# RWKV finishing stage: an earlier GpSimd sum, the square of deviations on ScalarE, its sum placed behind the product with v

**Profiler page.** How to read it: one execution, slowest core, us unless ns; L and a number is a source line. 1 busy time by engine, 2 the same in 40 slices (tenths; PEclk the granted TensorE clock), 3 DMA queues, 4 the chain that set the end, 5 groups by cost and what they waited for, 6 DMA issues and landing times. The chain is left out here.

```text
span 2048.3 us, 48154 instructions
## 1 busy us (share of the span) xinstructions
PE 1858.0 (91%) x20004; PEld 1755.1 (86%) x20004; DVE 1048.8 (51%) x1964; ACT 604.5 (30%) x1362; POOL 738.7 (36%) x522
## 2 busy tenths in 40 slices
PE   6989997789974899999966998999999999999997
PEld 5979996579963787888845998999999999999997
DVE  7218535877247666667576245343434343434344
ACT  6311133332244555555423222020202020101122
POOL 3223242434332233223343513434343444343433
PEclk8999998899987999999967999999999999999998
DMA  9741012211300000000022201111111111111113
GB/s 366 237 146 42 23 42 80 67 35 42 99 18 5 7 4 4 4 4 3 4 83 103 62 11 37 47 37 46 38 51 33 51 31 51 32 50 36 46 37 118
DMA packets 145950, 114.23 MB, mean 56 GB/s; under 512 B 13018, under 2 KB 130289, under 8 KB 145021
## 3 DMA queue, kind: packets, MB, share of 16 engines
q1 hardware_dynamic: 145536, 111.79, 17.5%
q10 hardware_dynamic: 253, 0.08, 0.0%
HBM read 99.01 MB, written 12.84 MB: 55 GB/s over the span
## 5 line engine op out<-in xcount | busy, mean ns | idle before, releaser
L502 PE MATMUL bank<-YT_r,Z_r 128*128 128x384 f32 x2304 | 402.6, 335 | 3.2 <-DVE YT_r L2993 3.2
L502 PEld LDWEIGHTS bank<-YT_r,Z_r 128*128 128x128 f32 x2304 | 398.9, 188 | 5.9 <-issue 5.0
L2648 DVE SCALAR_TENSOR_TENSOR XT<-bank,MOD,XT 128x384 f32 (+5 forms) x288 | 142.3, 515 | 320.9 <-PE bank L502 318.5
L502 PE MATMUL bank<-HT_r,W_r 128*128 128x384 f32 x1296 | 258.2, 341 | 4.4 <-PEq L111 4.4
L502 PEld LDWEIGHTS bank<-HT_r,W_r 128*128 128x128 f32 x1296 | 230.8, 190 | 6.0 <-issue 5.4
L2949 ACT ACTIVATE PAD<-PAD,up_bias 128x384 f32<-128x384 f32 (+2 forms) x128 | 65.2, 533 | 554.5 <-DVE PAD L2987 554.5
L480 POOL TENSOR_TENSOR Z_r<-Z,ones 128x512 fp32r<-128x512 f32 x64 | 87.8, 1372 | 297.6 <-DMA Z<-in_mlp_w 297.6
L480 POOL TENSOR_TENSOR W_r<-Z,ones 128x1024 fp32r<-128x1024 f32 x32 | 78.2, 2444 | 197.3 <-DMA Z<-in_mlp_w 197.1
L502 PE MATMUL bank<-Z_r,W_r 128*128 128x388 f32 (+1 forms) x720 | 139.8, 336 | 2.1 <-POOL Z_r L486 2.1
L502 PE MATMUL bank<-Z_r 128*128 128x388 f32 (+1 forms) x720 | 140.1, 337 | 0.0
L502 PEld LDWEIGHTS bank<-Z_r,W_r 128*128 128x128 f32 x720 | 126.1, 188 | 2.4 <-POOL Z_r L486 2.4
(11 more groups left out here) (426 smaller groups left out, 3356.4 us busy)
## 6 DMA issues: line engine op xcount, KB each, us to landing
Z<-in_w_mod SPq DMA_DIRECT2D x12, 2048.0 KB, 13.3
Z<-in_mlp_w SPq DMA_DIRECT2D x32, 512.0 KB, 4.4
Z<-in_mlp_w SPq DMA_DIRECT2D x64, 256.0 KB, 2.8
YT<-gate_rows_x SPq DMA_DIRECT2D x18, 384.0 KB, 4.0
YT<-in_w_in SPq DMA_DIRECT2D x12, 512.0 KB, 3.8
PAD<-in_w_in SPq DMA_DIRECT2D x10, 512.0 KB, 4.6
XT<-residual SPq DMA_DIRECT2D x1, 4608.0 KB, 13.5
out<-HT SPq DMA_DIRECT2D x9, 512.0 KB, 2.7
```

The costliest lines, as they stand in the source:

```text
L502: mm = nc.tensor.matmul(out, w[slot][:, k, :], x(k, g), start=(n == 0 and k == 0), stop=(n == 2 and k == self.blocks - 1))
L2648: ins = nc.vector.scalar_tensor_tensor(out=x, in0=S.PS[3 * slot + g][:, a:b], scalar=S.MOD[:, ds(col, 1), c:c + 1].rearrange("p a b -> p ( ...
```

**Timings so far.**

- time, median of three runs (lowest, highest): 2052.94 us (2051.46, 2055.0)
- the profiled execution: its time, its span: 2050.03 us, 2048.3 us
- first and last of the stage's GpSimd sums, start: 1035.5 us, 1091.0 us
- TensorE clock granted, 1036 to 1061 us; 1061 to 1091 us: 0.55; 0.61
- VectorE busy, 1036 to 1061 us; 1061 to 1091 us: 21.00 of 25.00 us; 28.10 of 30.00 us
- GpSimd busy in the same stretches: 12.18 us; 23.99 us
- ScalarE busy in the same stretches: 7.15 us; 6.64 us

**Reference program.**

```python
def _head_norm(x, g, n_heads):
    shp = x.shape
    xf = x.astype(jnp.float32).reshape(shp[:-1] + (n_heads, shp[-1] // n_heads))
    mu = jnp.mean(xf, axis=-1, keepdims=True)
    var = jnp.mean(jnp.square(xf - mu), axis=-1, keepdims=True)
    y = ((xf - mu) * lax.rsqrt(var + HEAD_EPS)).reshape(shp)
    return y * g.astype(jnp.float32)
...
    k_dir = k[:, :, None, :] * (1 + (a - 1) * k_a)
...
    y = _head_norm((ys[0] + ys[1]).reshape(bsz, t, C_W), ln_g, C_H)
    bonus = jnp.sum((r[:, :, None, :] * k_dir * r_k).astype(f32).reshape(bsz, t, N_DIR, C_H, C_N), axis=(2, 4))
    y = y + (bonus[..., None] * v.astype(f32).reshape(bsz, t, C_H, C_N)).reshape(bsz, t, C_W)
    return (y * g.astype(f32)).astype(z.dtype), S
```

**Modification.** Three things move. GpSimd's sum of tile t waits for its own last product of tile t - 1 instead of the bonus matmul of tile t - 1; the wait for that matmul moves to the last product, which overwrites the matmul's operand. The square of the deviations goes from VectorE to ScalarE, behind the scaling of the same tile in its order. The sum of the squares of tile t + 1 goes behind the product with v of tile t on VectorE, ahead of the three adds. The division, the sum and the deviations keep their places.

```diff
--- before.py
+++ after.py
@@ -580,6 +580,27 @@
         nc.vector.tensor_tensor(sq, dev, dev, ALU.mult).then_inc(self.squared.sem, 1)
         dve.wait_ge(self.squared.sem, self.squared.at(j))
         nc.vector.tensor_reduce(st[:, 1, :], sq, AX.X, ALU.add).then_inc(self.varied.sem, 1)
+
+    def centre(self, dve, j, x):
+
+        nc, S, st, dev, h = self.S.nc, self.S, self.stat, self.dev, self.heads
+        S.apart(dve)
+        nc.vector.tensor_reduce(st[:, 0, :], x, AX.X, ALU.add).then_inc(self.summed.sem, 1)
+        dve.wait_ge(self.summed.sem, self.summed.at(j))
+        if later(j):
+            dve.wait_ge(self.normed.sem, self.normed.last(j))
+        S.apart(dve)
+        nc.vector.scalar_tensor_tensor(
+            out=dev, in0=st[:, 0, :].unsqueeze(2).to_broadcast([P, h, N]), scalar=-1.0 / N, in1=x,
+            op0=ALU.mult, op1=ALU.add).then_inc(self.centred.sem, 1)
+
+    def square(self, act, j, sq):
+        act.wait_ge(self.centred.sem, self.centred.at(j))
+        self.S.nc.scalar.activation(sq, self.dev, ACT.Square).then_inc(self.squared.sem, 1)
+
+    def vary(self, dve, j, sq):
+        dve.wait_ge(self.squared.sem, self.squared.at(j))
+        self.S.nc.vector.tensor_reduce(self.stat[:, 1, :], sq, AX.X, ALU.add).then_inc(self.varied.sem, 1)
 
     def divide(self, dve, j, out):
         nc, st, dev, h = self.S.nc, self.stat, self.dev, self.heads
@@ -2545,7 +2566,7 @@
     def sum_pool(pool, t):
         at = slice(t * P, (t + 1) * P)
         if t:
-            pool.wait_ge(f["bonus"].sem, f["bonus"].at(t - 1))
+            pool.wait_ge(f["r_k"].sem, f["r_k"].at(t - 1))
         nc.gpsimd.tensor_tensor(KS, C.A[:, 0, :, at], C.A[:, 1, :, at], ALU.add).then_inc(f["a_sum"].sem, 1)
 
     def scale_act(act, t):
@@ -2562,22 +2583,25 @@
         pool.wait_ge(f["k_scale"].sem, f["k_scale"].at(t))
         nc.gpsimd.tensor_tensor(KS, KS, S.Z[:, 3:6, at], ALU.mult).then_inc(f["k_both"].sem, 1)
         pool.wait_ge(f["k_both"].sem, f["k_both"].at(t))
+        if t:
+            pool.wait_ge(f["bonus"].sem, f["bonus"].at(t - 1))
         nc.gpsimd.tensor_tensor(M, KS, S.Z[:, 0:3, at], ALU.mult).then_inc(f["r_k"].sem, 1)
 
-    def spread_dve(dve, t):
-        S.apart(dve)
-        norm.spread(dve, t, C.Y[:, ds(t, 1), :].rearrange("p a (h c) -> p (a h) c", h=H), SQ)
+    def centre_dve(dve, t):
+        norm.centre(dve, t, C.Y[:, ds(t, 1), :].rearrange("p a (h c) -> p (a h) c", h=H))
 
     def step_dve(dve, t, after):
         at = ds(tokens_of(dve, t), P)
         norm.divide(dve, t, YN)
         if after is not None:
-            spread_dve(dve, after)
+            centre_dve(dve, after)
         dve.wait_ge(f["bonus"].sem, f["bonus"].at(t))
         if later(t):
             dve.wait_ge(f["normed_v"].sem, f["normed_v"].last(t))
         nc.vector.tensor_tensor(BV, S.Z[:, 6:9, at], S.PS[1][:, 0:3 * P].rearrange("p (h t) -> p h t", h=3),
                                 ALU.mult).then_inc(f["bonus_v"].sem, 1)
+        if after is not None:
+            norm.vary(dve, after, SQ)
         dve.wait_ge(f["bonus_v"].sem, f["bonus_v"].at(t))
         dve.wait_ge(f["turned"].sem, f["turned"].at(t))
         for p in range(NP):
@@ -2625,6 +2649,7 @@
             act.preload_act_table_set(EXP_LN)
             scale_act(act, 0)
             for t in range(NT):
+                norm.square(act, t, SQ)
                 norm.scalar(act, t)
                 if t + 1 < NT:
                     scale_act(act, t + 1)
@@ -2634,7 +2659,8 @@
             nc.vector.tensor_tensor(coef[:, 1, :], S.PT[:, ka:ka + NP], S.PT[:, rk:rk + NP], ALU.mult)
             nc.vector.scalar_tensor_tensor(out=coef[:, 2, :], in0=C.one_ka[:, :], scalar=2.0, in1=S.PT[:, rk:rk + NP],
                                            op0=ALU.mult, op1=ALU.mult).then_inc(ready.sem, 1)
-            spread_dve(dve, 0)
+            centre_dve(dve, 0)
+            norm.vary(dve, 0, SQ)
             tiles_ahead(dve, step_dve)
 
 
```

**Outcome.** New time over old: 0.9966, so close to no change.

The changed kernel took 2044.15 us, the median of five runs (2042.2 to 2047.58), against 2052.94 us (2051.46 to 2055.0, now also over five runs) before. The medians lie 8.8 us apart; the ratio on record is 0.9966 of the time, with a 95% interval of 0.9955 to 0.9977, which is 7 us less, 4.7 to 9.2 us by the interval. The profiled execution of the changed kernel took 2047.58 us, its slowest of the five, with a span of 2045.9 us; its span is only 2.4 us shorter than that of before, since the rest of the program, which did not change, took 4.2 us longer in it. So the stage is compared by itself.

A forecast was written before the change was run, and what follows sets the result against it. Middle tiles were taken as bound by a ring through GpSimd, then by a second ring, and tiles 4 to 7 by GpSimd; about 0.5 us, minus 0.7 us, plus a 2 to 3 us lead made about 2.5 us: 2050.6 us, 2047.5 to 2053.5.

The forecast's parts named there:

- A ring through GpSimd and the bonus matmul: Middle tiles: sum, scaling, two products, bonus matmul, next sum; sums 6.43 us apart, GpSimd waiting 1.78 us; the change opens it.
- A second ring: Middle tiles, gate to gating plus the sum of squares: binds next at 6.2 to 6.35 us, gaining about 0.5 us over three tiles.
- The first tile loses about 0.7 us: First tile: ScalarE squares only behind the scaling and the adds wait for that sum, costing about 0.7 us.
- GpSimd's lead: Tiles 4 to 7: a lead of some 2 to 3 us, won before tile 4, is spent over these tiles.
- the removed wait is worth nothing: Tiles 4 to 7: GpSimd is full and the matmul is done before the sum starts, so no gain there.
- a pace of about 7.4 us: Tiles 4 to 7: the pace stays GpSimd's, about 7.4 us; sums stood 7.53 us apart before.
- The division meets the weights' work: VectorE, tiles 4 to 7: the division should meet GpSimd's weights' work in place of the square, which VectorE held for 2.58 us.
- Slower, at 2057 us: Division waits out 2.66 us in all four tiles, second ring lengthens: 1 us lost a tile; slower by over 0.2% given 0.07.

**Why the prediction missed: the direction was right, the size was not.**

The main cause of the gain is that GpSimd's sum of the next tile no longer waits for the bonus matmul. With that wait moved alone the kernel took 2044.88 us, 0.9973 of the time before (0.9959 to 0.9986), and the stage 58.04 us in place of 64.01 us; the whole change took 2044.15 us, 0.9966 (0.9955 to 0.9977), and 57.43 us. Moving the square to ScalarE and its sum behind the product with v, with the old wait kept, made the kernel slower, 2058.77 us, 1.0048 (1.0032 to 1.0065). Once the wait is open, that part shows no gain that can be told from none: the two intervals overlap, and the 0.61 us between the stages is less than the 0.75 us or so that one tile at a higher TensorE clock was worth.

The forecast was 2050.6 us with a range of 2047.5 to 2053.5 us, about 2.5 us less in the stage; it came to 2044.15 us, and 6.58 us less in the stage. Two steps failed: a sum that was added up wrongly, and a pace that was taken as fixed. Point by point (a ring is a chain of operations that ends by releasing the start of the next tile's chain):

- *A ring through GpSimd and the bonus matmul sets the middle tiles, and the change opens it.* Right. Before, GpSimd stood idle 1.78 us for the matmul before each of four sums, 7.1 us in all. After, no sum waits; the wait stands before GpSimd's last product, and took 0.79 and 0.32 us in two tiles.
- *A second ring (gate, bonus, product with v, sum of squares, adds, gating) then binds.* Right in kind: the next gate waits for the gating, and the bonus matmul follows the gate without idle time. *Its length would be 6.2 to 6.35 us, a gain of about 0.5 us over three tiles.* Wrong: this term was mis-sized, and mostly by its addition. The six durations it names (gate 1.65, bonus 1.65, product with v 0.55, adds 0.87, gating 0.55, sum of squares 0.55 us) add up to 5.82 us and not to 6.22 us; no run shows the other 0.40 us. From start to start the ring measured 1.43 + 1.65 + 0.47 + 0.46 + 1.01 + 0.71 = 5.73 us. Overlap and hand-offs nearly cancel: the bonus matmul starts 1.43 us after a gate recorded at 1.64 us, and VectorE operations recorded at 0.55 us start 0.46 or 0.47 us apart, while adds and gating, 0.87 and 0.55 us, took 1.01 and 0.71 us to the next start. At 5.82 us the same reasoning gives 0.6 us a tile, some 1.8 us over three tiles, and 2049.3 us in all, still far above what was measured. Over tiles 1 to 3 the gain was 19.37 - 16.45 = 2.92 us, about 0.75 us of it the clock's.
- *The first tile loses about 0.7 us behind ScalarE's scaling.* Right: 9.04 against 8.21 us.
- *GpSimd's lead, 2 to 3 us, is spent over tiles 4 to 7.* Right in part, and its size by luck: tile 4 took 5.73 us in place of 8.08 us, 2.35 us less. The lead itself was larger, and not all of it was spent. The first weights' operation started 2.91 us behind tile 3's gating before, and 1.21 us ahead of it after, 4.1 us earlier; in tiles 5 and 6 the operation still came 2.2 us earlier (0.18 us behind the gating, before 2.36 us).
- *In tiles 4 to 7 the removed wait is worth nothing, and GpSimd keeps a pace of about 7.4 us.* This step failed. GpSimd does keep the pace (with the weights' operations put behind the last tile, these tiles fell to between 4.97 and 5.73 us), but the pace became 7.03 us, from 7.53 us. The removed wait let GpSimd start earlier against VectorE: before, its last product and the weights' operation started while VectorE was in an operation on two SBUF operands, and took 1.19 and 2.66 us; after, they start beside operations that have at most one operand in SBUF, and take 0.99 and 2.35 us; the 0.20 and 0.31 us are the 0.50 us of the pace. It is the phase (when GpSimd's operations start against VectorE's) and not the missing square: with the wait moved alone and the square still on VectorE, the same operations took 0.99 and 2.35 us, and the tiles 7.02 us. Tiles 5 to 7 gained 1.62 us, and the last tile, whose bonus matmul no longer waited for GpSimd's last product, 0.52 us: 2.14 us (28.35 - 26.21) that the forecast had at nothing.
- *The division meets the weights' work in place of the square.* Right: it took 2.47 us beside it. It cost nothing, since GpSimd set the pace there.
- *Slower, at 2057 us, if the division waits in every tile and the longer second ring binds.* That waiting came, in three of the four tiles, with divisions of 2.38 to 2.47 us, and was harmless. The risk that was really there lay elsewhere: the square behind the scaling on ScalarE, with the old wait, closes a ring of 7.92 us through GpSimd, ScalarE, VectorE and TensorE. Only the moved wait keeps it open.

The terms add up to the stage: -0.83 us in the first tile, +2.92 in tiles 1 to 3, +2.35 in tile 4, +2.14 in tiles 5 to 8, together 6.58 us.

**What to carry to other kernels.**

When a wait that closes a ring is opened, the ring that binds next sets the gain, so add its terms up twice: here six durations that make 5.82 us were put at 6.22 us, and the gain of a tile, 0.6 to 0.7 us, came out at 0.1 to 0.2 us. Plain recorded durations were good to 0.1 us of the measured 5.73 us, as overlap and hand-offs cancelled. A wait that was already satisfied in some tiles can still be worth something there, since opening it in earlier tiles changes which operations of two engines meet. And each part of a combined change is to be tried alone: here one part, the moved wait, carried the gain, and the other, the moved square and its sum, alone cost 7.85 us of the stage.

**What the runs showed of the hardware that was not expected.**

VectorE and GpSimd hold each other up in both directions, and the one that waits is recorded as busy. In the kernel before, a 128x384 square took 0.56 us alone and 2.58 or 2.59 us when it started inside GpSimd's 2.66 us operation; in the other direction that operation, 2.35 us after the change, took 2.66 us when it started inside VectorE's deviations. VectorE's sums over one SBUF operand kept 0.54 us beside GpSimd, and operations of which one operand lay in PSUM kept 0.55 us. The Trainium skill, "SBUF — State Buffer", section "SBUF: two separate sides", describes an exclusive lock on the port pair that the two engines share, taken by VectorE operations with two SBUF inputs against a GpSimd operation that reads SBUF, whichever starts first, for the whole instruction. The traces agree: the square ended 0.4 us after GpSimd's operation did (1068.86 against 1068.45 us). So VectorE's 28.10 busy us of 30.00 before held about 2 us of waiting in each of these four tiles, and its load was no sign that VectorE had to be relieved: what paid was to take GpSimd's wait away.

TensorE's clock changed the measure of single tiles: the six gate matmuls took 1.64 us at a granted clock of 0.50 (1.2 GHz), behind 2.18 us of idle time, and 0.93 us one tile later, in a window at 0.87, behind 2.20 us of idle time. A gate of 0.93 us stands ahead of tile 3's gating in the profile of the whole change, of tiles 2 and 5 with the wait moved alone, and of tiles 2 and 7 with the weights' operations behind the last tile, so a comparison of stages to better than about 0.8 us cannot be had from one profile of each.
